# Hymba layer on eight cores: output projection in pieces of 384 and 128 columns, another warm-up, and small copies moved up

## The chip, the cores and the metric

The kernel runs on 8 cores of one Trainium2 chip as one program. The time is device microseconds of the slowest core: every run gives one number, and a kernel's time is the median of its runs. The cores exchange nothing. Each computes 64 of the 512 tokens, and for that the keys and values of all tokens.

## What is computed

One decoder layer with 512 tokens of width 1024. The reference, cut to its skeleton:

```python
h = rmsnorm(x, pre_norm_g)
proj = h @ w_in                       # q, k, v of both mixers, gates, z
kc = silu(blocks(rope(k_cmp)) @ w1k) @ w2k      # compressed keys, values alike
o_a = g[0] * o_cmp + g[1] * o_slc + g[2] * o_win     # mixer A, 8 heads
o_b = dilated_mixture(rope(q_b), rope(k_b), v_b)     # mixer B, 8 heads
mixed = concat([o_a * silu(z_a), o_b * silu(z_b)])
y = mixed @ w_out
out = x + y * rsqrt(mean(y * y) + 1e-6) * post_norm_g
```

## The kernel before

Every engine has an order of work that is written out by hand, and waits for the others on semaphores. The input projection runs over 16 panels of weights, called periods (PERIODS, L55): panels 0 to 7 are the keys and values of mixer A (384 columns for each of two chunks of 128 input rows), 8 to 15 keys and values of mixer B (512 columns). Products are made in a short float format in three parts, high by high, low by high and high by low (main_half, L838, with parts, L809, and three, L803). So each raw panel is split: ScalarE rounds it to w_h (split_high, L362), VectorE subtracts to get w_l (split_low, L546). x is split in the same way, chunk by chunk. Period 16 holds eight tiles of the output weights. Other products (q, z, the hidden layers of the compression, the output projection) are plain fp32 on half of the array's columns, two halves at a time (aux, L874; half_out, L869). All weights are loaded by SP, in the order of TILES (L56), into 12 and then 14 slots; each load waits until its slot is free (load_weights, L292).

**Start.** POOL zeroes some tiles (L349 to L354) and signals zeroed. TensorE then makes WARM_UP products of zeros (L798), waits for the first chunk of x, makes WARM_DATA products of it (L801), whose results nobody reads, and goes to the first chunk's products (first_chunk, L1068: L1074, L1077, L1080, four products each, first for the keys' panel, then for the values'). These wait for x_h from ScalarE (L442) and for w_h from VectorE (L631). After them main_half begins with L827, L831 and L834, at first for the second chunk.

**Middle.** Scores of mixer A go through VectorE (mask, L582), ScalarE (exps, L375: the exponential in place in prob), VectorE (norm, L594), TensorE (transposed, L942: transposes to PSUM bank 2) and ScalarE (read_weights, L380, which copies them to pt, L385). The steps of ScalarE are in one loop over the periods (L469), those of VectorE in another (L698). TensorE's order around the place is: compressed_keys, main_half(9, 1), compressed_scores, scores(0), four qb tiles, scores(1), transposed(0), main_half(10, 0), transposed(1), main_half(10, 1), transposed(2) (L1126 to L1139). transposed(n) waits for n copies (pt_read, L948).

**Tail.** The output projection (project_out, L904) has 64 tokens of 1024 columns, held as two halves of 512 columns on partitions 0 to 63 and 64 to 127. It goes in two pieces of columns (Y_PIECES, L60), each in a PSUM bank of its own: heads 0 to 3, then 4 and 5, then 6 and 7, each time for both pieces. ScalarE squares and sums a piece (L531), TensorE adds the sums of the two halves (L1214), ScalarE takes the root (L533), VectorE the reciprocal (L786), and scales both pieces and adds x (L788). SP stores each (L343).

Of the kernel before, what the change touches and what calls it, by code (L numbers as in the profile page):

```python
# [7 lines left out]
ALU = mybir.AluOpType  # L8
ACT = mybir.ActivationFunctionType
AX = mybir.AxisListType.X  # L10
F32 = mybir.dt.float32
# [3 lines left out]
CORES = 8  # L15
P = 128
# [43 lines left out]
Y_PIECES = [(slice(0, 256), 4), (slice(256, 512), 3)]  # L60
# [24 lines left out]
WARM_UP, WARM_DATA = 5, 3  # L85
# [20 lines left out]
def hymba_kernel(nc, x_first, x_singles, x_pairs, xo, posi, w_narrow, w_wide, w_gate, pos_k, pos_v, w2k_in, w2v_in, post_g,  # L106
                 consts, out):
    ctx = ExitStack()
    with ctx:
# [82 lines left out]
        ssq, ones, eps = sq[:, 2, :], sb("ones", [P, 1]), sb("eps", [P, 1])  # L192
# [98 lines left out]
        def _(sp):  # L291
# [49 lines left out]
            for n, (cols, bank) in enumerate(Y_PIECES):  # L341
                sp.wait_ge(y_done, n + 1)
                sp.dma_start(out[n], y_out[:, cols]).then_inc(y_stored, 16)  # L343
            sp.wait_ge(y_stored, 32)

        @block.gpsimd
        def _(pool):
            G = nc.gpsimd
            G.memset(ones[:, :], 1.0)  # L349
            G.memset(eps[:, :], EPS)  # L350
            G.memset(vbd[:, :], 0.0).then_inc(zeroed, 1)
            G.memset(h1vt[:, :, :, :], 0.0)
            G.memset(kbd_h[:, :], 0.0)
            G.memset(kbd_l[:, :], 0.0).then_inc(zeroed, 1)  # L354

        @block.scalar
        def _(act):
            A = nc.scalar
            act.wait_ge(zeroed, 1)
            A.activation(y_stat[:, 6:7], vbd[:, 0:1], ACT.Copy)  # L360
# [82 lines left out]
            split_high(7)  # L443
            A.activation(y_stat[:, 7:8], eps[:, :], ACT.Sqrt)
# [24 lines left out]
            for p in range(9, 16):  # L469
# [5 lines left out]
                if p < 15:  # L475
                    split_high(p + 1)
                if p == 9:
                    act.wait_ge(c_mm, 1)
                    act.wait_ge(zeroed, 2)
                    for g in range(2):  # L480
                        rows = slice(HD * g, HD * g + HD)
                        last = A.activation(r32(kbd_h[rows, CP * g:CP * g + NB]), ps[rows, 2, NB * g:NB * g + NB], ACT.Copy)
                    last.then_inc(c_hi, 1)
                    exps(0)
                    exps(1)
                    act.wait_ge(cs_shift, 1)
                    A.activation(cs[:, :, :, :], cs[:, :, :, :], ACT.Exp, scale=SCALE).then_inc(cs_exp, 1)
                    exps(2)
                    exps(3)
                    read_weights(0)  # L490
# [38 lines left out]
            for n, (cols, bank) in enumerate(Y_PIECES):  # L529
                act.wait_ge(y_mm, n + 1)  # L530
                A.activation(y_squares[:, cols], ps[:, bank, 0:256], ACT.Square, accum_out=y_stat[:, n:n + 1]).then_inc(y_sq, 1)  # L531
# [4 lines left out]
        def _(dve):  # L536
# [161 lines left out]
            for p in range(9, 16):  # L698
                if p < 15:
                    split_low(p + 1)  # L700
                if p == 9:
# [5 lines left out]
                    last.then_inc(c_done, 1)  # L707
                    dve.wait_ge(m_load, 16)
# [71 lines left out]
            for n, (cols, bank) in enumerate(Y_PIECES):  # L780

                dve.wait_ge(y_sq, n + 1)
                last = V.tensor_tensor(y_out[:, cols], ps[:, bank, 0:256], gpost[:, cols], ALU.mult)
# [8 lines left out]
        def _(pe):  # L792
# [4 lines left out]
            for _ in range(WARM_UP):  # L797
                T.matmul(ps[:, 7, 0:P], vbd[:, :], vbd[:, :], start=True, stop=True)  # L798
# [105 lines left out]
            def project_out(cols, bank, heads):  # L904

                for o in heads:
                    for half in range(2):
                        w = raw_tile(TILES.index(("wo", o)))[:, 512 * half + cols.start:512 * half + cols.stop]
                        last = half_out(half, m_sum[:, o, :], w, ps[:, bank, 0:256], o == 0, o == 7)
                return last  # L910
# [142 lines left out]
            def norm_sum(n):  # L1053

                if n == 0:
                    pe.wait_ge(sq_summed, 1)
# [271 lines left out]
```

## Time and profile before

| | us |
|---|---|
| median of 3 runs | 136.21 |
| the 3 runs | 154.58, 135.25, 136.21 |
| the profiled execution | 135.96 |
| its span, slowest core (core 2) | 134.0 |
| spans of the eight cores | 131.5 to 134.0 |
| busy on core 2: TensorE / VectorE / ScalarE | 128.0 / 67.1 / 63.1 |

The span goes from the first to the last instruction of a core; the 2.0 us around it belong to the execution. Busy times overlap. A row of a timeline gives the start, the time until the last of its instructions ends, and in brackets the idle time of the engine ahead of it with what ended that. One fp32 product gives two records. The ends of TensorE's products are modelled and overlap with the next.

### The profile page before, as it was taken

The page shows a single profiled execution, that of the slowest core. Times are in us where ns is not written, and L with a number is a line of the kernel's source. Part 1 is how long each engine was busy: PE and PEld are TensorE (multiplying, and loading weights), DVE is VectorE, ACT ScalarE, POOL GpSimd, SP SyncE. Part 2 cuts the span into 40 slices and gives each one's busy share as a digit, 9 for nine tenths or more (in the row PEclk, how much of TensorE's full clock was granted, in tenths as well). Part 3 has the DMA queues.
Part 4 walks back from the last instruction along what each step waited for, and adds up shares of the span by engine and source line. Part 5 has one row for each costly group of instructions (what it writes and reads, how often), then busy time and mean ns, then how long its engine had stood idle before and what let it go on. Part 6 is the DMA issues. An engine that isn't in the chain of part 4 may idle for free.

```text
span 134.0 us, 2257 instructions; the slowest of 8 cores (131.5 to 134.0 us)
## 1 busy us (share of the span) xinstructions
PE 128.0 (96%) x884; PEld 104.0 (78%) x884; DVE 67.1 (50%) x177; ACT 63.1 (47%) x123; POOL 0.8 (1%) x10
## 2 busy tenths in 40 slices
PE   6899999999999999999999999999999999999970
PEld 6799999999998776668886666686788667876840
DVE  0548690999136058035546746435936575140122
ACT  4348842977049163233314292454947545406030
POOL 2000000000000000000000000000000000000000
PEclk9999999999999999999999999999999999999998
DMA  3799899999999799999999999780000000003102
GB/s 100 207 292 329 264 333 295 325 341 333 332 317 297 243 300 311 323 319 307 356 352 352 333 338 330 196 319 6 0 0 0 5 0 0 2 0 88 73 0 78
DMA packets 9818, 28.13 MB, mean 210 GB/s; under 512 B 1488, under 2 KB 2768, under 8 KB 9808
## 3 DMA queue, kind: packets, MB, share of 16 engines
q1 hardware_dynamic: 9808, 27.99, 64.9%
q8 instruction: 7, 0.11, 0.4%
q14 instruction: 3, 0.02, 0.1%
HBM read 27.72 MB, written 0.26 MB: 209 GB/s over the span
## 4 chain that ended last, share of the span: by engine, by line
PE 91%; DMA 3%; ACT 2%; DVE 1%; DVEq 0%; issue 0%
PE ps L872 22%; PE ps L827 11%; PE ps L831 11%; PE ps L834 11%; PE ps L805 5%; PE ps L806 4%; PE ps L807 4%; PE ps L970 3%; PE ps L926 3%; PE ps L956 3%; DMA xin<-in_x_first 3%; PE ps L1074 2%; PE ps L1080 1%; PE ps L1077 1%; PE ps L801 1%; PE ps L937 1%
## 5 line engine op out<-in xcount | busy, mean ns | idle before, releaser
L550 DVE TENSOR_TENSOR w_l<-raw,w_h 128x1024 fp32r<-128x1024 f32 (+2 forms) x15 | 15.4, 1027 | 12.5 <-ACT w_h L368 12.4
L827 PE MATMUL ps<-w_h,x_h 128*128 128x384 f32 (+1 forms) x76 | 19.9, 377 | 0.0
L831 PE MATMUL ps<-w_h,x_l 128*128 128x384 f32 (+1 forms) x76 | 18.9, 364 | 0.0
L834 PE MATMUL ps<-w_l,x_h 128*128 128x384 f32 (+1 forms) x76 | 18.9, 364 | 0.0
L368 ACT ACTIVATE w_h<-raw 128x1024 fp32r<-128x1024 f32 (+2 forms) x15 | 13.5, 897 | 6.1 <-PE ps L834 5.3
L834 PEld LDWEIGHTS ps<-w_l,x_h 128*128 128x128 f32 x76 | 13.9, 189 | 1.5
L831 PEld LDWEIGHTS ps<-w_h,x_l 128*128 128x128 f32 x76 | 13.9, 189 | 1.5
L872 PE MATMUL ps<-raw,xs 128*64 128x256 f32 x128 | 14.7, 382 | 0.0
L827 PEld LDWEIGHTS ps<-w_h,x_h 128*128 128x128 f32 x76 | 13.1, 189 | 1.6 <-issue 1.0
L872 PEld LDWEIGHTS ps<-raw,xs 128*64 128x64 f32 x128 | 8.8, 137 | 4.8 <-issue 0.8
L805 PE MATMUL ps<-w_h,x_h 128*128 128x384 f32 (+1 forms) x28 | 10.6, 380 | 0.0
L806 PE MATMUL ps<-w_h,x_l 128*128 128x384 f32 (+1 forms) x28 | 10.1, 361 | 0.0
L807 PE MATMUL ps<-w_l,x_h 128*128 128x384 f32 (+1 forms) x28 | 10.1, 361 | 0.0
L378 ACT ACTIVATE prob<-prob,nmx 128x512 f32<-128x512 f32 x8 | 5.7, 715 | 7.7 <-DVE nmx L591 7.7
L385 ACT ACTIVATE pt<-ps 128x512 f32<-128x512 f32 x8 | 4.8, 598 | 8.3 <-PE ps L956 6.6
L591 DVE CUSTOM_DVE_ANT_0 prob<-ps,cst 128x512 f32<-128x512 f32 x8 | 5.2, 689 | 5.5 <-PE ps L926 5.5
L872 PE MATMUL ps<-raw,m_sum 128*64 128x256 f32 x64 | 7.3, 381 | 0.0
L442 ACT ACTIVATE x_h<-xin 128x512 fp32r<-128x512 f32 x8 | 5.6, 718 | 3.7 <-DMA xin<-in_x_first 1.9
L660 DVE SCALAR_TENSOR_TENSOR x_l<-xin,x_h 128x512 fp32r<-128x512 f32 x8 | 5.8, 748 | 1.8 <-ACT x_h L442 1.8
L872 PEld LDWEIGHTS ps<-raw,m_sum 128*64 128x64 f32 x64 | 4.5, 137 | 2.3 <-issue 0.4
L807 PEld LDWEIGHTS ps<-w_l,x_h 128*128 128x128 f32 x28 | 5.3, 189 | 0.5
L805 PEld LDWEIGHTS ps<-w_h,x_h 128*128 128x128 f32 x28 | 5.3, 189 | 0.4
(187 smaller groups left out, 180.1 us busy)
## 6 DMA issues: line engine op xcount, KB each, us to landing
raw<-in_w_wide SPq DMA_DIRECT2D x36, 512.0 KB, 11.4
raw<-in_w_narrow SPq DMA_DIRECT2D x6, 384.0 KB, 10.1
late_raw<-in_w_wide SPq DMA_DIRECT2D x4, 512.0 KB, 12.5
xin<-in_x_pairs SPq DMA_DIRECT2D x2, 512.0 KB, 10.3
raw<-in_w_narrow SPq DMA_DIRECT2D x4, 192.0 KB, 5.0
xin<-in_x_singles SPq DMA_DIRECT2D x3, 256.0 KB, 6.7
cst<-in_consts SPq DMA_DIRECT2D x1, 480.0 KB, 9.1
xin<-in_x_first SPq DMA_DIRECT2D x1, 260.0 KB, 3.4
```

The source lines that it names most:

```text
L368: A.activation(r32(w_h[:, p % WB, c]), raw_tile(k)[:, c], ACT.Copy).then_inc(w_hi, 1)
L378: A.activation(t, t, ACT.Exp, bias=nmx[:, n:n + 1], scale=-1.0, accum_out=den[:, n:n + 1]).then_inc(p_exp, 1)
L442: A.activation(r32(x_h[:, c, :]), xraw[:, c, :], ACT.Copy, scale=gpre[:, c:c + 1]).then_inc(x_hi, 1)
L550: V.tensor_tensor(r32(w_l[:, p % WB, c]), raw_tile(k)[:, c], w_h[:, p % WB, c], ALU.subtract)\
L660: V.scalar_tensor_tensor(r32(x_l[:, c, :]), xraw[:, c, :], gpre[:, c:c + 1], x_h[:, c, :], ALU.mult, ALU.subtract).then_inc(x_lo, 1)
L805: T.matmul(dst, r32(lh), r32(rh_), start=first, stop=False)
L806: T.matmul(dst, r32(ll), r32(rh_), start=False, stop=False)
L807: return T.matmul(dst, r32(lh), r32(rl), start=False, stop=last)
L827: T.matmul(banks[t], r32(x_h[:, c, tokens]), r32(wh), start=c == 0, stop=False)
L831: T.matmul(banks[t], r32(x_l[:, c, tokens]), r32(wh), start=False, stop=False)
L834: last = T.matmul(banks[t], r32(x_h[:, c, tokens]), r32(wl), start=False, stop=False)
L872: return T.matmul(dst[half, :], lhs, rhs, start=first, stop=last)
```

## The change

It has four parts. The pieces of the output projection are columns 0 to 383 and 384 to 511 of each half, where they were 256 and 256, and the output tensor is (128, 512) for (2, 128, 256), put in order again on the host. The warm-up has six products of zeros and two of x for five and three; the zeros come from a new tile of one column, zeroed first by POOL and read with step 0, and the waits for the other memsets move to where those tiles are used. In period 9, the rounding of panel 10 (ScalarE) and its subtraction (VectorE) go behind the small copies to kbd_h and kbd_l. And read_weights(0) goes ahead of exps(2) and exps(3).

```diff
-Y_PIECES = [(slice(0, 256), 4), (slice(256, 512), 3)]
+Y_PIECES = [(slice(0, 384), 4), (slice(384, 512), 3)]
-WARM_UP, WARM_DATA = 5, 3
+WARM_UP, WARM_DATA = 6, 2
...
-                sp.dma_start(out[n], y_out[:, cols]).then_inc(y_stored, 16)
+                sp.dma_start(out[:, cols], y_out[:, cols]).then_inc(y_stored, 16)
...
             G = nc.gpsimd
+            G.memset(zero[:, :], 0.0).then_inc(zeroed, 1)
             G.memset(ones[:, :], 1.0)
...
-            A.activation(y_stat[:, 6:7], vbd[:, 0:1], ACT.Copy)
+            A.activation(y_stat[:, 6:7], zero[:, :], ACT.Copy)
...
             split_high(7)
+            act.wait_ge(zeroed, 2)
             A.activation(y_stat[:, 7:8], eps[:, :], ACT.Sqrt)
...
-                if p < 15:
+                if p < 15 and p != 9:
                     split_high(p + 1)
                 if p == 9:
                     act.wait_ge(c_mm, 1)
-                    act.wait_ge(zeroed, 2)
+                    act.wait_ge(zeroed, 3)
...
                     last.then_inc(c_hi, 1)
+                    split_high(10)
                     exps(0)
                     exps(1)
                     act.wait_ge(cs_shift, 1)
                     A.activation(cs[:, :, :, :], cs[:, :, :, :], ACT.Exp, scale=SCALE).then_inc(cs_exp, 1)
+                    read_weights(0)
                     exps(2)
                     exps(3)
-                    read_weights(0)
...
-                A.activation(y_squares[:, cols], ps[:, bank, 0:256], ACT.Square, accum_out=y_stat[:, n:n + 1]).then_inc(y_sq, 1)
+                A.activation(y_squares[:, cols], ps[:, bank, 0:cols.stop - cols.start], ACT.Square, accum_out=y_stat[:, n:n + 1]).then_inc(y_sq, 1)
...
-                if p < 15:
+                if p < 15 and p != 9:
                     split_low(p + 1)
...
                     last.then_inc(c_done, 1)
+                    split_low(10)
                     dve.wait_ge(m_load, 16)
...
-                T.matmul(ps[:, 7, 0:P], vbd[:, :], vbd[:, :], start=True, stop=True)
+                T.matmul(ps[:, 7, 0:P], zero[:, 0:1].to_broadcast([P, P]), zero[:, 0:1].to_broadcast([P, P]), start=True,
+                         stop=True)
...
                 if n == 0:
+                    pe.wait_ge(zeroed, 2)
                     pe.wait_ge(sq_summed, 1)
```

TensorE's order at the start, before, from the zero products (L798) to the first products with rounded weights (L1074):

```order
L798 MATMUL ps<-vbd 128x128 [waits zeroed]
L798 MATMUL ps<-vbd 128x128 x4
L801 MATMUL ps<-xin 128x128 [waits x_load0]
L801 MATMUL ps<-xin 128x128 x2
L1074 MATMUL ps<-w_h,x_h 128x384 [waits x_hi,first_key_hi]
L1074 MATMUL ps<-w_h,x_h 128x384 x3
```

and now, where the same lines are L803, L807 and L1081:

```order
L803 MATMUL ps<-zero 128x128 [waits zeroed]
L803 MATMUL ps<-zero 128x128 x5
L807 MATMUL ps<-xin 128x128 [waits x_load0]
L807 MATMUL ps<-xin 128x128
L1081 MATMUL ps<-w_h,x_h 128x384 [waits x_hi,first_key_hi]
L1081 MATMUL ps<-w_h,x_h 128x384 x3
```

One product of x has become one of zeros; what follows is as it was.

ScalarE's order in period 9, before, from the rounding of panel 10 (w_h<-raw) over the copies to kbd_h, the exponentials (prob) and the copy of the first transposes (pt<-ps) to the rounding of panel 11:

```order
L368 ACTIVATE w_h<-raw 128x1024 [waits w_used,w_load4]
L482 ACTIVATE kbd_h<-ps 64x31 [waits zeroed,c_mm]
L482 ACTIVATE kbd_h<-ps 64x31
L378 ACTIVATE prob,den<-prob,nmx 128x512 [waits s_masked] x2
L487 ACTIVATE cs<-cs 128x128 [waits cs_shift]
L378 ACTIVATE prob,den<-prob,nmx 128x512 [waits s_masked] x2
L385 ACTIVATE pt<-ps 128x512 [waits pt_tr]
L373 ACTIVATE stack<-ps,rn 128x256 [waits w_used]
L368 ACTIVATE w_h<-late_raw 128x1024 [waits w_used,w_load13]
```

and now:

```order
L484 ACTIVATE kbd_h<-ps 64x31 [waits zeroed,c_mm]
L484 ACTIVATE kbd_h<-ps 64x31
L369 ACTIVATE w_h<-raw 128x1024 [waits w_used,w_load4]
L379 ACTIVATE prob,den<-prob,nmx 128x512 [waits s_masked] x2
L490 ACTIVATE cs<-cs 128x128 [waits cs_shift]
L386 ACTIVATE pt<-ps 128x512 [waits pt_tr]
L379 ACTIVATE prob,den<-prob,nmx 128x512 [waits s_masked] x2
L374 ACTIVATE stack<-ps,rn 128x256 [waits w_used]
L369 ACTIVATE w_h<-late_raw 128x1024 [waits w_used,w_load13]
```

The rounding of panel 10 stands behind the two copies to kbd_h, and the copy of the first transposes ahead of the second pair of exponentials.

TensorE's order at the end, before, from the product of the last head pair's first piece to the sum over partitions (L1214):

```order
L872 MATMUL ps<-raw,m_sum 64x256 [waits collected]
L872 MATMUL ps<-raw,m_sum 64x256 x7
L1214 MATMUL ps<-y_stat,cst 128x1 [waits y_sq] x2
```

and now:

```order
L878 MATMUL ps<-raw,m_sum 64x384 [waits collected]
L878 MATMUL ps<-raw,m_sum 64x384 x3
L878 MATMUL ps<-raw,m_sum 64x128 x4
L1221 MATMUL ps<-y_stat,cst 128x1 [waits y_sq] x2
```

The eight products of this step are four of 384 columns and four of 128.

## Rows read from the trace of the kernel before

**Rows 1.** The page: shares of the chain of work that ended last.
```profile
PE 91%; DMA 3%; ACT 2%; DVE 1%; DVEq 0%; issue 0%
```

**Rows 2.** The list of cores: span and mean granted clock.
```profile
core 1: 131.5 us, clock 0.999
core 2: 134.0 us, clock 0.997
...
core 5: 133.7 us, clock 0.993
```

**Rows 3.** Timeline of PE, core 2: start us, us, what, [idle before <-releaser].
```profile
1.06 2.50 PE L798 MATMUL ps<-vbd 128*128 128x128 f32 x10 [1.06 <-POOL vbd L351]
4.14 1.65 PE L801 MATMUL ps<-xin 128*128 128x128 f32 x6 [0.57 <-DMA xin<-in_x_first]
5.44 1.63 PE L1074 MATMUL ps<-w_h,x_h 128*128 128x384 f32 x4
6.86 1.48 PE L1077 MATMUL ps<-w_h,x_l 128*128 128x384 f32 x4
8.14 1.48 PE L1080 MATMUL ps<-w_l,x_h 128*128 128x384 f32 x4
...
11.87 0.86 PE L827 MATMUL ps<-w_h,x_h 128*128 128x384 f32 x4
```

**Rows 4.** The same of core 1.
```profile
3.68 1.57 PE L801 MATMUL ps<-xin 128*128 128x128 f32 x6
4.98 0.97 PE L1074 MATMUL ps<-w_h,x_h 128*128 128x384 f32 x4
...
9.26 0.96 PE L827 MATMUL ps<-w_h,x_h 128*128 128x384 f32 x4
```

**Rows 5.** The same of core 5.
```profile
4.07 1.65 PE L801 MATMUL ps<-xin 128*128 128x128 f32 x6 [0.51 <-DMA xin<-in_x_first]
6.10 1.65 PE L1074 MATMUL ps<-w_h,x_h 128*128 128x384 f32 x4 [0.38 <-DVE w_h L631]
...
11.68 0.86 PE L827 MATMUL ps<-w_h,x_h 128*128 128x384 f32 x4
```

**Rows 6.** Timeline of core 2, all engines, 75 to 82 us.
```profile
75.60 0.66 PE L956 MATMUL ps<-cst,prob 128*128 128x128 f32 x4
...
76.43 0.72 ACT L378 ACTIVATE prob<-prob,nmx 128x512 f32<-128x512 f32 x1 [2.61 <-DVE nmx L591]
...
77.49 0.86 PE L834 MATMUL ps<-w_l,x_h 128*128 128x512 f32 x3
...
77.98 0.60 ACT L385 ACTIVATE pt<-ps 128x512 f32<-128x512 f32 x1
...
78.63 0.66 PE L956 MATMUL ps<-cst,prob 128*128 128x128 f32 x4 [0.29 <-ACT pt L385]
...
79.78 0.60 ACT L385 ACTIVATE pt<-ps 128x512 f32<-128x512 f32 x1
...
80.52 0.86 PE L834 MATMUL ps<-w_l,x_h 128*128 128x512 f32 x3
...
81.22 0.60 PE L956 MATMUL ps<-cst,prob 128*128 128x128 f32 x4
```

**Rows 7.** Timeline of POOL, core 2, the kernel's first memsets.
```profile
0.74 0.10 POOL L349 MEMSET ones<- 128x1 f32 x1 [0.29 <-POOLq L1320]
...
0.80 0.21 POOL L351 MEMSET vbd<- 128x128 f32 x1
```

**Rows 8.** Timeline of ACT, core 2, 64 to 68 us.
```profile
64.80 1.05 ACT L368 ACTIVATE w_h<-raw 128x1024 fp32r<-128x1024 f32 x1
67.57 0.40 ACT L482 ACTIVATE kbd_h<-ps 64x31 fp32r<-64x31 f32 x2 [1.72 <-PE ps L1023]
```

**Rows 9.** Timeline of core 2, the tail.
```profile
129.25 0.38 ACT L531 ACTIVATE y_sq_out<-ps 128x256 f32<-128x256 f32 x1 [0.39 <-PE ps L872]
...
130.19 0.26 ACT L533 ACTIVATE y_stat<-ps,eps 128x1 f32<-128x1 f32 x1 [0.47 <-PE ps L1214]
```

More of the change, by code:

```diff
@@ L190, in hymba_kernel @@
         trn, red, tab = (sb(n, [P, 2, 6, NF]) for n in ("trn", "red", "tab"))
-        ssq, ones, eps = sq[:, 2, :], sb("ones", [P, 1]), sb("eps", [P, 1])
+        ssq, ones, eps, zero = sq[:, 2, :], sb("ones", [P, 1]), sb("eps", [P, 1]), sb("zero", [P, 1])
         var, std, rn = sb("var_v", [P, 6]), sb("std_v", [P, 6]), sb("rn", [P, 6])
@@ L782, in _ @@
                 dve.wait_ge(y_sq, n + 1)
-                last = V.tensor_tensor(y_out[:, cols], ps[:, bank, 0:256], gpost[:, cols], ALU.mult)
+                last = V.tensor_tensor(y_out[:, cols], ps[:, bank, 0:cols.stop - cols.start], gpost[:, cols],
+                                       ALU.mult)
             link(last)
@@ L908, in project_out @@
                         w = raw_tile(TILES.index(("wo", o)))[:, 512 * half + cols.start:512 * half + cols.stop]
-                        last = half_out(half, m_sum[:, o, :], w, ps[:, bank, 0:256], o == 0, o == 7)
+                        last = half_out(half, m_sum[:, o, :], w, ps[:, bank, 0:cols.stop - cols.start], o == 0, o == 7)
                 return last
@@ L1321 @@
     args = [nc.dram_tensor(n, v.shape, mybir.dt.from_np(v.dtype), kind="ExternalInput").ap() for n, v in maps[0].items()]
-    args.append(nc.dram_tensor("out", (2, P, 256), F32, kind="ExternalOutput").ap())
+    args.append(nc.dram_tensor("out", (P, 512), F32, kind="ExternalOutput").ap())
     hymba_kernel(nc, *args)
@@ L1325 @@
     out = np.stack([r.results[c]["out"] for c in range(CORES)])
-    out = out.reshape(CORES, 2, 2, OWN, 256).transpose(0, 3, 2, 1, 4)
+    out = out.reshape(CORES, 2, OWN, 512).transpose(0, 2, 1, 3)
     return out.reshape(CORES // 2, 2, OWN, DM).transpose(0, 2, 1, 3).reshape(1, S, DM)
```

## The prediction

> **What bounds the kernel now.** I read the page's chain first: TensorE carries 91% of it, and DMA only 3% [rows 1]. So the end moves by what TensorE waits for or does more slowly, and by the tail behind its last product. Then the list of cores: spans go from 131.5 to 134.0 us though all cores run the same instructions [rows 2]. Where do 2.5 us come from? The timeline of TensorE's first 12 us answers, read core by core. The group to look for is L827, the first products of the third weight panel. It starts at 9.26 on core 1, 11.68 on core 5 and 11.87 on core 2 [rows 3 to 5]. Span less that start is 131.5 - 9.26 = 122.2, 133.7 - 11.68 = 122.0 and 134.0 - 11.87 = 122.1. So all that follows L827's first group costs each of them 122 us, and the slowest core is the one that begins it last.
>
> Within the start, core 1 needs 9.26 - 4.98 = 4.28 us for its six groups of four 384-column products (0.71 each) [rows 4]. Core 2 needs 11.87 - 5.44 = 6.43, and there the distance from one group to the next is 8.14 - 6.86 = 1.28, 320 ns for a product of 384 columns: the 1.2 GHz level, where core 1 is at 2.4 GHz already [rows 3]. What TensorE did before differs too: on core 2 it stood idle for 0.57 us between the zero products (L798) and the x products (L801), on core 5 for 0.51 and then for another 0.38 until its weights were rounded; on core 1 no such wait is listed. Core 5 needs 11.68 - 6.10 = 5.58 for its six groups, between the two.
>
> Last I went along the 122 us for places where TensorE stands. The timeline shows one that another engine causes: the transposes of L956 at 78.63, released by ScalarE's copy of the transposes before (L385, 77.98 for 0.60). That copy sits behind two exponentials, the first at 76.43, while what it copies was finished at 75.60 + 0.66 = 76.26 [rows 6].
>
> **The change, part by part.**
>
> (a) *Start.* POOL now zeroes one column first. Before, vbd was zeroed at 0.80 for 0.21 and TensorE began at 1.06; the new memset takes the place of ones, 0.74 to 0.84 [rows 7], so TensorE may begin at about 0.89, 0.17 earlier (0, if TensorE is not ready itself). The three x products on core 2 took from 4.14 to the start of the next group at 5.44, 1.30 or 0.43 each [rows 3]. A sixth zero product adds those 0.43, so the zero products end 0.43 - 0.17 = 0.26 later, and the idle ahead of x falls from 0.57 to 0.31 on core 2, from 0.51 to 0.25 on core 5. Operands read with step 0 are in no row here; I take them at the same price.
> One x product fewer lets the first group start up to 0.43 earlier where nothing else is awaited: core 2 waits for rounded weights no longer than about 5.0. But on core 5, where the key weights land late (its group at 6.10 was released by VectorE's w_h [rows 5]), it starts when it started before, and the idle ahead of it grows by 0.43, to 0.81. So the edit mends the start of cores like 2 and not that of cores like 5. The slowest core would then be core 5 or its like. The two ends for its L827: six groups at core 1's pace from 6.10, 6.10 + 4.28 = 10.4; six at the low level, 6.10 + 6 x 1.28 = 13.8. The nearest row is core 5 itself, 11.68, with less idle in one place and more in the other. I take 11.68: 11.87 - 11.68 = **0.19 us** gained; 1.5 at one end, -1.9 at the other.
> The Trainium skill, "TensorE: Matmul & The Clock Gate", Part 1, says that the monitor behind the clock runs freely, so that the same kernel shows different numbers of slow products from run to run. By that rule what TensorE did is only half of it, and any one core's rise is drawn anew each time; with eight cores one is usually late. The sum would then be (b) and (c) alone, which is my second rival. The rows of the eight cores agree with it in that the spans scatter; they do not tell a draw from a cause.
>
> (b) *Middle.* ScalarE's copy of the first transposes (read_weights(0)) moves ahead of exponentials 2 and 3. It can run from 76.30 to 76.90, where the first of them is due at 76.43; so they slip by 0.47 at most, and with them norm(1) on VectorE, which transposed(2) needs only at about 80.7. What TensorE saves: before, the transposes ended at 78.63 + 0.66 = 79.29, with the products ahead of them ended at 77.49 + 0.86 = 78.35: 0.94 us. The next transposes, which wait for nobody, end at 81.22 + 0.60 = 81.82 behind products that ended at 80.52 + 0.86 = 81.38: 0.44 us [rows 6]. The gain is **0.50 us**, on every core; 0 if another wait stands there. Who is late next? All that ScalarE does behind the exponentials ends 0.60 - 0.47 = 0.13 earlier, TensorE is 0.50 earlier. The copy of transposed(1), now ended at 79.78 + 0.60 = 80.38, ends at 80.25, and transposed(2) wants it at 81.22 - 0.50 = 80.72 [rows 6]: 0.47 of cover is left.
> The small copies to kbd_h and the rounding of panel 10 change places: now 64.80 for the one of 1.05, 67.57 for the others [rows 8], with ScalarE idle between. Panel 10 is then rounded at about 68.0, 3.2 us later, and TensorE wants it only behind the transposes at 75.60. That idle time hides it, and I cost it at nothing; without this cover it would cost up to 3.2 us. VectorE's split moves with it and frees a raw slot later, on which SP's queue waits; the tile that goes there is an output weight, wanted at the tail, and the one ahead of it in that queue waits for the qb products, which come later still. The new waits for zeroed (TensorE's ahead of norm_sum, ScalarE's ahead of its Sqrt) are for memsets of the first microseconds, and what is queued behind them loses nothing.
>
> (c) *Tail.* The same products, 384 and 128 columns for 256 and 256: TensorE's last product ends where it did. The second square now takes 128 columns: between the 0.26 of a one-column operation and the 0.38 of 256 [rows 9], so 0 to 0.12 less, I take **0.06 us**. The first square (384) ends about when the second may start, which could eat it. VectorE's two last operations take the same columns together either way, but the first piece is stored later and SP's second issue follows it, some 0.1 later, for a second transfer of half the size. I take both as cancelling; range -0.2 to +0.2.
>
> Sum: 0.19 + 0.50 + 0.06 = 0.75. The profiled execution took 135.96 us, with a span of 134.0 and 2.0 around it. 135.96 - 0.75 = **135.2 us**. The median of the runs shown is 136.21, the lowest 135.25; with a slowest core drawn from eight I leave the forecast on the profiled execution's scale.
>
> **The rivals.**
> 1. *Every core's clock is up in time.* For: core 1 shows it, and the idle ahead of x shrinks on all. Against: core 5 gets more idle ahead of their first group. Then L827 starts no later than 10.4, the gain is 1.5 + 0.56, and the time 135.96 - 2.06 = 133.9.
> 2. *The start gains nothing*, since it is drawn and some core is always late: 135.96 - 0.56 = 135.4. It differs from the forecast by a tenth or two and shares its range.
> 3. *The stall moves.* VectorE's norm or ScalarE's later copies end last behind the new order, and the 0.50 come back in part: with 0.19 + 0.25 + 0.06 left, 135.96 - 0.50 = 135.5. For: two exponentials slip by 0.47. Against: the cover of 0.47 above. I take half the gain.
> 4. *Slower: the late core falls to the low level for all six groups.* One product of x fewer leaves core 5 idle for 0.81 right ahead of its real work; if its clock then stays at 1.2 GHz throughout, L827 starts at 13.8, 1.9 later than the slowest now, against 0.56 gained: 135.96 + 1.9 - 0.56 = 137.3. It decides from the point where the slowest L827 starts later than 11.87 + 0.56 = 12.43. For: the gap is the largest in any of these rows. Against: on core 5 the clock rose with 0.38 there.
>
> **How the numbers follow.** Forecast (with its near twin, rival 2) 0.60, of which rival 2 has 0.25; rival 1 0.15; rival 3 0.13; rival 4 0.12. The range reaches down near rival 1 and up to half way between the forecast and rival 4: 134.1 to 136.4. About 2% (2.7 us) is what a measurement can tell from no change. No case here reaches 2.7 us in either direction; what lies past it is a case whose size I have wrong, more likely at the start on the good side. Faster 0.06, within 2% 0.91, slower 0.03.
>
> **What would show each step.** (a) TensorE's first product at about 0.9; idle ahead of the x products at most 0.3; the slowest core's L827 group at 11.4 to 11.9; span less that start 121.5 on every core. Wrong, if late cores are those whose idle ahead of x was short. (b) L385 for the first transposes before the third exponential, no wait ahead of the second transposes, and the same 0.5 between panel 10's and panel 11's products. Wrong, if a wait of like size stands within the next 10 us. (c) From TensorE's last product of L872's to the last VectorE operation the same within 0.1. The prediction falls if span less L827's start isn't 121.5 (then the middle holds something else), or if the slowest core starts L827 before 10.5 or after 12.5.

## The result, and the profile after

The changed kernel took 135.16 us (median of 20 runs), the kernel before 135.84 (20 runs). The ratio is 0.9929, with a 95% interval of 0.9903 to 0.9954: 0.7% faster, and not more than 1%. The forecast was 135.2. In some executions, whatever the kernel, the cores of one die or of both show a lower granted clock and the time is some per cent longer; the ratios, and the averages over executions further down, leave these out, and so the ratio isn't the quotient of the two medians (0.995).

The profiled execution of the changed kernel took 133.60 us, less than the median, because none of its cores is late. The list of cores shows it (span and mean granted clock of each):

```profile
core 0: 131.3 us, clock 0.996
...
core 2: 131.6 us, clock 0.998
core 3: 131.7 us, clock 0.999
...
core 7: 131.0 us, clock 0.991
```

All eight lie within 0.7 us, where before they went from 131.5 to 134.0 [rows 2]. Most other executions look the same but for one core, or two: in 11 of the 20 the time is 135.1 to 135.5, and there the slowest core has 133.1 to 133.5 while most others have 131 to 132. In the 5 executions of 133.5 to 133.9 no core is beyond 131.9. In these 16 executions the kernel's time is thus a floor of about 133.6, plus 1.6 whenever one of eight cores is late (a further one took 134.24, three took 136.1 to 137.1). Of the 20 executions of the kernel before, none took less than 135.07. A profile of one execution can't show how often a core is late.

The start on core 3, the slowest now (timeline of TensorE; L803 and L807 are the products of zeros and of x, L1081 to L1087 the first chunk's, L833 is what was L827):

```profile
0.89 2.93 PE L803 MATMUL ps<-zero 128*128 128x128 f32 x12 [0.89 <-POOL zero L349]
3.72 1.22 PE L807 MATMUL ps<-xin 128*128 128x128 f32 x4
4.63 1.21 PE L1081 MATMUL ps<-w_h,x_h 128*128 128x384 f32 x4
5.68 0.86 PE L1084 MATMUL ps<-w_h,x_l 128*128 128x384 f32 x4
6.37 0.86 PE L1087 MATMUL ps<-w_l,x_h 128*128 128x384 f32 x4
7.77 0.97 PE L1081 MATMUL ps<-w_h,x_h 128*128 128x384 f32 x4 [0.54 <-ACT w_h L428]
...
10.14 0.97 PE L833 MATMUL ps<-w_h,x_h 128*128 128x384 f32 x4
```

The products of zeros begin at 0.89 for 1.06 [rows 3] and twelve records take 2.93 for 2.50 with ten: the zeros read with step 0 cost what the others did. No wait ahead of x is listed. The first chunk runs at the 2.4 GHz level from its second group on (6.37 - 5.68 = 0.69 a group); what keeps core 3 behind is 0.54 of waiting for the rounded value weights. L833 starts at 10.14 here and at 9.43 to 9.92 on the other seven cores, against 9.26 to 11.87 before.

Period 9 on the same core (timeline; L386 is the copy of transposes, L379 the exponential, L962 the transposes):

```profile
73.98 0.66 PE L962 MATMUL ps<-cst,prob 128*128 128x128 f32 x4
...
74.67 0.60 ACT L386 ACTIVATE pt<-ps 128x512 f32<-128x512 f32 x1 [2.47 <-PE ps L962]
...
75.17 0.71 ACT L379 ACTIVATE prob<-prob,nmx 128x512 f32<-128x512 f32 x1
...
75.87 0.86 PE L840 MATMUL ps<-w_l,x_h 128*128 128x512 f32 x3
...
76.57 0.60 PE L962 MATMUL ps<-cst,prob 128*128 128x128 f32 x4
...
79.11 0.60 PE L962 MATMUL ps<-cst,prob 128*128 128x128 f32 x4
```

The copy stands ahead of the exponential and runs while TensorE is in the products of panel 10. The second transposes end at 76.57 + 0.60 = 77.17 behind products that ended at 75.87 + 0.86 = 76.73: 0.44 us, as those at 79.11 and as forecast, for 0.94 before [rows 6]. Span less the start of L833 is 121.5 to 121.7 us on seven cores (131.7 - 10.14 = 121.6 on this one) and 122.1 on core 2 (see the position codes below), against 122.0 to 122.2 before.

The tail on the same core (timeline; L878 are the last products, L534 the squares, L536 the root, L793 VectorE's last operations):

```profile
125.52 1.57 PE L878 MATMUL ps<-raw,m_sum 128*64 128x384 f32 x13
...
126.69 0.49 ACT L534 ACTIVATE y_sq_out<-ps 128x384 f32<-128x384 f32 x1 [5.83 <-PE ps L878]
...
127.17 0.27 ACT L534 ACTIVATE y_sq_out<-ps 128x128 f32<-128x128 f32 x1
...
128.01 0.26 ACT L536 ACTIVATE y_stat<-ps,eps 128x1 f32<-128x1 f32 x1 [0.47 <-PE ps L1221]
...
128.57 0.88 DVE L793 SCALAR_TENSOR_TENSOR y_out<-y_out,y_stat,x_own 128x384 f32<-128x384 f32 x2
```

and of the kernel before, core 2, what stands around [rows 9]:

```profile
126.66 2.55 PE L872 MATMUL ps<-raw,m_sum 128*64 128x256 f32 x22
...
130.75 0.88 DVE L788 SCALAR_TENSOR_TENSOR y_out<-y_out,y_stat,x_own 128x256 f32<-128x256 f32 x2
```

The square of 384 columns takes 0.49 and that of 128 takes 0.27, for 0.38 and 0.38 [rows 9], and the second can only start where the first lets it: 127.17, which is 0.48 behind 126.69 and 0.08 behind the last product's end (125.52 + 1.57 = 127.09), for 0.04 before. The root then starts 0.92 behind that end, for 0.98 before (130.19 - 129.21), and VectorE's last operation ends 2.36 behind it for 2.42. On average over the eight cores both are 0.07 earlier. But from the end of the last products to the end of the span it is 4.71 us on average, and 4.70 before: what the squares save doesn't reach the end of the span.

### The profile page after: what moved, and what is told of

The parts are those of the page before. It is cut to its first block, busy times and chain, and to the rows that moved or that the text cites. A ratio compares the mean times of both kernels' runs of the same rounds, so it can differ in the third digit from the quotient of the medians.

```text
span 131.7 us, 2259 instructions; the slowest of 8 cores (131.0 to 131.7 us)
## 1 busy us (share of the span) xinstructions
PE 126.3 (96%) x884; PEld 101.5 (77%) x884; DVE 66.9 (51%) x177; ACT 62.7 (48%) x123; POOL 0.8 (1%) x11
## 4 chain that ended last, share of the span: by engine, by line
PE 91%; DMA 4%; ACT 1%; SPq 1%; DVE 1%; issue 0%; DVEq 0%
PE ps L878 22%; PE ps L833 12%; PE ps L837 12%; PE ps L840 12%; PE ps L811 5%; PE ps L812 4%; PE ps L813 4%; DMA raw<-in_w_narrow 4%; PE ps L962 3%; PE ps L976 3%; PE ps L932 3%; PE ps L943 1%; PE ps L966 1%; PE ps L986 1%; PE ps L999 1%; PE ps L921 1%
## 5 line engine op out<-in xcount | busy, mean ns | idle before, releaser
L553 DVE TENSOR_TENSOR w_l<-raw,w_h 128x1024 fp32r<-128x1024 f32 (+2 forms) x15 | 15.3, 1027 | 10.8 <-ACT w_h L369 10.8
L833 PE MATMUL ps<-w_h,x_h 128*128 128x384 f32 (+1 forms) x76 | 20.0, 378 | 0.0
L369 ACT ACTIVATE w_h<-raw 128x1024 fp32r<-128x1024 f32 (+2 forms) x15 | 13.4, 896 | 3.5 <-PE ps L840 3.0
L878 PE MATMUL ps<-raw,xs 128*64 128x256 f32 x128 | 14.7, 382 | 0.0
L833 PEld LDWEIGHTS ps<-w_h,x_h 128*128 128x128 f32 x76 | 13.0, 189 | 1.9 <-issue 1.0
L878 PEld LDWEIGHTS ps<-raw,xs 128*64 128x64 f32 x128 | 8.8, 137 | 4.8 <-issue 0.8
L811 PE MATMUL ps<-w_h,x_h 128*128 128x384 f32 (+1 forms) x28 | 10.6, 380 | 0.0
L812 PE MATMUL ps<-w_h,x_l 128*128 128x384 f32 (+1 forms) x28 | 10.1, 361 | 0.0
L813 PE MATMUL ps<-w_l,x_h 128*128 128x384 f32 (+1 forms) x28 | 10.1, 361 | 0.0
L386 ACT ACTIVATE pt<-ps 128x512 f32<-128x512 f32 x8 | 4.8, 596 | 10.6 <-PE ps L962 8.9
L379 ACT ACTIVATE prob<-prob,nmx 128x512 f32<-128x512 f32 x8 | 5.7, 713 | 4.0 <-DVE nmx L594 4.0
L878 PE MATMUL ps<-raw,m_sum 128*64 128x384 f32 (+1 forms) x64 | 7.3, 381 | 0.0
L878 PEld LDWEIGHTS ps<-raw,m_sum 128*64 128x64 f32 x64 | 4.0, 137 | 3.2 <-issue 3.2
## 6 DMA issues: line engine op xcount, KB each, us to landing
raw<-in_w_wide SPq DMA_DIRECT2D x36, 512.0 KB, 11.4
raw<-in_w_narrow SPq DMA_DIRECT2D x6, 384.0 KB, 10.2
late_raw<-in_w_wide SPq DMA_DIRECT2D x4, 512.0 KB, 13.1
```

The lines of the kernel that those rows point to most:

```text
L369: A.activation(r32(w_h[:, p % WB, c]), raw_tile(k)[:, c], ACT.Copy).then_inc(w_hi, 1)
L379: A.activation(t, t, ACT.Exp, bias=nmx[:, n:n + 1], scale=-1.0, accum_out=den[:, n:n + 1]).then_inc(p_exp, 1)
L553: V.tensor_tensor(r32(w_l[:, p % WB, c]), raw_tile(k)[:, c], w_h[:, p % WB, c], ALU.subtract)\
L811: T.matmul(dst, r32(lh), r32(rh_), start=first, stop=False)
L812: T.matmul(dst, r32(ll), r32(rh_), start=False, stop=False)
L813: return T.matmul(dst, r32(lh), r32(rl), start=False, stop=last)
```

## The experiments

All ratios are to the kernel before, run in between on the same chip. "Rest" is span less the start of the L827 group, the figure by which period 9 and the tail can be read apart from the start, core by core.

**The copy of the first transposes moved, alone.**

```diff
                     A.activation(cs[:, :, :, :], cs[:, :, :, :], ACT.Exp, scale=SCALE).then_inc(cs_exp, 1)
+                    read_weights(0)
                     exps(2)
                     exps(3)
-                    read_weights(0)
```

> The kernel before with one edit: ScalarE's copy of the first transposes (read_weights(0)) ahead of exps(2) and exps(3). Theory (the stall is real and goes): span less the start of L827 falls from 122.0 to 121.5 us on every core, no wait of TensorE for ScalarE's pt ahead of the second transposes; time down by 0.5 us, ratio 0.996. Rival (the stall moves): span less start stays within 0.2 of 122.0 and another wait of 0.3 or more is listed between 78 and 90 us.

Rest was 121.5 to 121.7 on all eight cores, 122.0 to 122.2 in the kernel before. TensorE's weight loads no longer waited 0.7 for pt, and no new wait of 0.2 or more was listed behind it. The ratio, 0.9955 (0.988 to 1.003), has the size expected but doesn't exclude zero. The eight cores settle it: the stall is real, goes, and doesn't come back elsewhere.

**The start alone.** The changed kernel with period 9 and the pieces put back.

```diff
-WARM_UP, WARM_DATA = 5, 3
+WARM_UP, WARM_DATA = 6, 2
...
+            G.memset(zero[:, :], 0.0).then_inc(zeroed, 1)
```

> The changed kernel with its order of ScalarE and VectorE in period 9 and its pieces (256 and 256) put back, so that the start alone is changed: zero tile first, six products of zeros and two of x. Theory: span less the start of L827 is 122.0 as in the kernel before; TensorE starts at 0.89; L827's first group starts earlier by some tenths on most cores, the slowest core by 0 to 0.4; time down by 0.1 to 0.4 us, ratio 0.997 to 0.999. Rival (the start carries all of the gain): ratio 0.993 here as in the change. Rival (late clock is drawn anew, no gain): ratio 1.000.

No time from this run can be compared. Its start can be read: L827's group began at 9.3 to 10.1 on all cores. It was run again:

> The changed start alone once more (order of period 9 and pieces as before), since the first such run had no undisturbed times. Theory: span less the start of L827 122.0, with a wait of TensorE for pt of 0.7 by its weight loads; ratio to the kernel before 0.996 to 0.999. Rival (the start carries all of the gain): ratio 0.993. Rival (nothing): 1.000.

The ratio, from five executions, was 1.003 (0.997 to 1.010): no gain, the last of the rivals. But not because the start didn't improve. Seven of the cores began L827's group at 9.4 to 10.7, one at 12.16. Rest was 122.0 to 122.3 on five cores and 122.5, 122.8 and 122.9 on three, and on these three TensorE waited 0.7, 0.9 and 1.1 us for kbd_l. This wait is in no row of the kernel before. What it is, the experiments after this one show.

**The pieces alone.** Y_PIECES, the slices that follow from it and the output tensor.

```diff
-Y_PIECES = [(slice(0, 256), 4), (slice(256, 512), 3)]
+Y_PIECES = [(slice(0, 384), 4), (slice(384, 512), 3)]
```

> The kernel before with the output projection, square, scaling and stores in pieces of 384 and 128 columns and nothing else. Theory: the distance from the root (ScalarE's last operation) to the end of the span changes by less than 0.2 us, the end of the products by less than 0.1; ratio 0.999 to 1.001. Rival (smaller last piece shortens the tail): 0.3 us or more between the last product and the end of the span, ratio 0.998 or less. Rival: 128-column products cost more than half of 256-column ones, and the tail grows by 0.2 us or more.

The root came 0.07 earlier behind the last products on every core, and the tail behind them was 4.65 us on average, within 0.06 of the kernel before, where single cores lie between 4.6 and 4.8; rest was 121.9 to 122.1 on seven cores. No time of it can be compared. The eighth core had a rest of 123.5 and a wait of 1.3 us for kbd_l: the first sight of that wait, in a kernel that has the old order of period 9. The tile of panel 10 had landed late there.

**The small copies ahead of panel 10's rounding, alone.**

```diff
-                if p < 15:
+                if p < 15 and p != 9:
                     split_high(p + 1)
...
                     last.then_inc(c_hi, 1)
+                    split_high(10)
```

(and the same on VectorE with split_low)

> The kernel before with the rounding and subtraction of panel 10 behind the copies to kbd_h and kbd_l in period 9, and nothing else. Theory: hidden altogether, span less the start of L827 122.0 as before, ratio 1.000 within 0.3%. Rival (late split holds a slot or panel 10): a new wait of TensorE for w_h or w_l near 76 us, up to 3 us more. Rival (kbd_l comes earlier and spares TensorE a wait ahead of the compressed scores): 0.1 to 0.3 us less.

The ratio was 0.997 (0.991 to 1.002). No core showed a new wait for w_h or w_l, and on the four whose granted clock was 0.99 or more rest was 122.0, 122.1, 122.3 and 122.4. No wait explains the 0.3 and 0.4 of two of them, but in the changed kernel, which has this order, they aren't there, so the move costs nothing; whether it gains, this run doesn't tell.

**The changed kernel with that order put back.** The inverse of the edit above, on the changed kernel.

> The changed kernel with the rounding and subtraction of panel 10 put back ahead of the copies to kbd_h and kbd_l. Theory (formed on the run with the pieces alone, where one core's weight tile for panel 10 landed late, its rounding held the small copies, and TensorE waited 1.3 us for kbd_l): most cores show span less the start of L827 of 121.5 as in the changed kernel, and one in ten or fewer shows 122.5 to 123.5 with a wait of TensorE for kbd_l; the time rises by 0 to 0.4 us. Rival (that wait was a freak of one run): no such core, time that of the changed kernel within 0.2. First theory of the prediction (hidden altogether): the same as this rival.

Two of eight cores had a rest of 122.9 and 123.6, with waits of 1.7 and 2.1 us of TensorE's weight loads for kbd_l; the other six 121.4 to 121.6. More than the one in ten expected. Core 0 (timeline; L369 is the rounding of panel 10, L484 kbd_h, L552 the subtraction, L707 kbd_l, L809 the first product that needs it):

```profile
66.45 1.06 ACT L369 ACTIVATE w_h<-raw 128x1024 fp32r<-128x1024 f32 x1 [3.64 <-DMA raw<-in_w_wide]
...
66.75 0.85 PE L838 MATMUL ps<-w_l,x_h 128*128 128x512 f32 x3
67.42 0.38 ACT L484 ACTIVATE kbd_h<-ps 64x31 fp32r<-64x31 f32 x2
67.55 1.23 DVE L552 TENSOR_TENSOR w_l<-raw,w_h 128x1024 fp32r<-128x1024 f32 x1 [2.77 <-ACT w_h L369]
68.80 0.39 DVE L707 TENSOR_TENSOR kbd_l<-ps,kbd_h 64x31 fp32r<-64x31 f32 x2
69.25 0.19 PEld L809 LDWEIGHTS ps<-kbd_h,qt_h 128*128 128x128 f32 x1 [2.08 <-DVE kbd_l L707]
```

The last bracketed figure of L369 is the reading: ScalarE stood for 3.64 us waiting for the tile to land, with the small copies queued behind, whose input TensorE had finished by 65.4. VectorE repeats it: kbd_l stands behind the subtraction of the same tile. TensorE was done with its products at 66.75 + 0.85 = 67.60 and started at 69.25. Over all the profiles (without the one with held copies below), counting the cores with a mean granted clock of 0.96 or more, a wait of 0.7 us or more for kbd_l stands on 6 of 42 cores with the old order: on 6 of the 24 of three kernels (pieces alone 1, this one 2, the start again 3), and on none of the 18 of the other three, the kernel before, the moved transposes' copy and the first run of the start. With the new order it stands on none of 52, in seven profiles. By the start it is, among those 42, 5 of 18 cores with the new one and 1 of 24 with the old, counts too small to lean on. No time of this kernel can be compared.
The kernel with the codes moved (below) has the counterpart, a tile that landed late on core 4 with the new order (timeline of ScalarE):

```profile
66.89 0.39 ACT L484 ACTIVATE kbd_h<-ps 64x31 fp32r<-64x31 f32 x2 [2.67 <-PE ps L1029]
68.94 1.06 ACT L369 ACTIVATE w_h<-raw 128x1024 fp32r<-128x1024 f32 x1 [1.66 <-DMA raw<-in_w_wide]
```

kbd_h is written at 66.89, when its input is there, and the tile of panel 10 may land at 68.9: nobody waits for it, and TensorE has no wait for kbd_l.

The profile of the changed kernel with the old order put back also shows what a late core is. Core 7, timeline of TensorE (L805 x, L1079 to L1085 the first chunk, L831 what was L827):

```profile
3.94 1.23 PE L805 MATMUL ps<-xin 128*128 128x128 f32 x4
5.27 1.65 PE L1079 MATMUL ps<-w_h,x_h 128*128 128x384 f32 x4
6.72 1.48 PE L1082 MATMUL ps<-w_h,x_l 128*128 128x384 f32 x4
8.00 1.48 PE L1085 MATMUL ps<-w_l,x_h 128*128 128x384 f32 x4
9.28 1.20 PE L1079 MATMUL ps<-w_h,x_h 128*128 128x384 f32 x4
...
11.70 0.86 PE L831 MATMUL ps<-w_h,x_h 128*128 128x384 f32 x4
```

and core 2 of the same execution:

```profile
4.07 0.89 PE L805 MATMUL ps<-xin 128*128 128x128 f32 x4 [0.25 <-DMA xin<-in_x_first]
5.21 0.96 PE L1079 MATMUL ps<-w_h,x_h 128*128 128x384 f32 x4 [0.25 <-DVE w_h L633]
6.01 0.86 PE L1082 MATMUL ps<-w_h,x_l 128*128 128x384 f32 x4
```

On core 7 the x products began at 3.94, the weight loads waited 0.4 for x and 0.4 for w_h, TensorE itself shows no idle time, and still it needed 1.45, 1.28 and 1.28 us for the first three groups, the 1.2 GHz level. On core 2 x came later and TensorE was idle twice for 0.25, and yet it was at the 2.4 GHz level from the first group on (0.80, 0.70). So the idle time ahead doesn't decide alone. Core 7 ended at 133.2, one of the late cores at the height at which most executions have one.

**Five and three in the changed kernel.**

```diff
-WARM_UP, WARM_DATA = 6, 2
+WARM_UP, WARM_DATA = 5, 3
```

> The changed kernel with five products of zeros and three of x (the zero tile stays, so TensorE still begins at 0.89). Theory (the swap of one x product for one of zeros is what mends the start): the idle ahead of the x products is 0.43 us longer than with six, 0.6 to 0.7 us where x lands at 4.1, the first L827 group starts 0.4 us or more later on such cores, the slowest core's L827 start is 11 us or later, and the time is that of the changed kernel plus 0.3 to 0.8 us. Rival (late weights set the slowest core): same time as the changed kernel, 135.2 within 0.3. Span less the start of L827 stays 121.5 in both.

The idle ahead of x was 0.6 to 0.9 on five cores, L827's group began at 10.2 to 11.4 (9.4 to 10.1 in the changed kernel's profile, 9.3 to 11.3 when it was profiled again), and rest was 121.4 to 121.6. The median was 135.11 us, the ratio 0.996 (0.991 to 1.002). So the swap moves the start by several tenths on the average core, 10.8 for 9.7 and 10.2, as the theory had it; but the median is that of the changed kernel, as the rival had it. The two kernels were not in one comparison, and their difference in time stays open below 0.5 us. The average span of all cores, over the executions, leans to the theory: it is 132.32 here for 132.97 of the kernel before beside it, 0.65 less, and for the changed kernel, in the last comparison, 1.13 less.

**No warm-up at all.** Zero products of each kind.

> The changed kernel without any warm-up product. Theory (what TensorE did ahead decides when the clock rises): the first groups run at 1.28 us each on all cores, the first L827 group starts 2 to 3.5 us later than with the warm-up, and the time is 2 to 3.5 us longer (ratio to the kernel before 1.01 to 1.02). Rival (the rise is drawn from a free-running clock and warm-up does little): L827 starts spread as with the warm-up, time within 0.5 us of the changed kernel.

The ratio was 0.998 (0.995 to 1.002), the median 135.88, 0.8 above the five-and-three kernel beside it, and not 2 to 3.5. L827's group began at 10.35 to 12.36. The first groups do run at 1.28 us, but the rise then comes after two groups on core 1 and after four on core 0, and the first group starts where it does with five and three, 4.6 to 5.6 for 4.7 to 5.6. Both sides of the expectation missed: five and three products are worth 0.8 us by the medians and 0.6 by the averages over executions (135.85 and 135.25).

**The small copies held back.** The old order, with three copies for nobody between the rounding and kbd_h.

```diff
                     split_high(p + 1)
                 if p == 9:
+                    A.activation(prob[:, :, :], x_h[:, 0:4, :], ACT.Copy)
+                    A.activation(pt[:, :, :], x_h[:, 4:8, :], ACT.Copy)
+                    A.activation(kb_sb[:, :, :], x_h[:, 0:3, :], ACT.Copy)
```

> The changed kernel with panel 10's rounding back ahead of the small copies, and between the two three copies on ScalarE that nobody needs (2048, 2048 and 1536 columns of x_h, some 5.4 us), so that kbd_h and kbd_l come late on every core as they do on a single one when a weight tile lands late. Theory (the price of the held copies is TensorE's wait, and beyond some length of it the clock falls too): TensorE waits 2.5 to 3.3 us for kbd_l on all cores; span less the start of L827 is 124 to 125 us; if TensorE comes back at its low level, the groups after the wait run at half pace for a stretch and the figure is 126 or more. Rival (other engines catch up behind the wait and most of it is won back): below 123.

The ratio was 1.047 (1.039 to 1.054), with 142.2 us. TensorE's loads waited 2.9 to 5.4 us, longer than expected on most cores, since late tiles add to the copies, and rest was 125.9 to 129.3, of which the wait alone explains 124.4 to 126.9. The windows of core 6 show the remainder (stretch, its length, busy time of TensorE's products and loads, VectorE, ScalarE and GpSimd with counts, then the granted clock of TensorE, DMA share and GB/s):

```profile
60.00:68.00 8.00, 8.00 (x42) 6.77 (x41) 3.57 (x8) 2.05 (x4) 0.00 (x0) 1.00 1.00 328
68.00:72.00 4.00, 0.69 (x3) 0.21 (x2) 1.15 (x1) 4.00 (x3) 0.00 (x0) 1.00 1.00 342
72.00:74.00 2.00, 0.38 (x2) 0.38 (x3) 0.37 (x2) 1.13 (x3) 0.00 (x0) 0.65 0.99 336
74.00:76.00 2.00, 2.00 (x10) 1.80 (x11) 0.00 (x0) 0.00 (x0) 0.00 (x0) 0.50 0.76 281
76.00:80.00 4.00, 4.00 (x24) 2.01 (x22) 2.90 (x11) 1.77 (x5) 0.00 (x0) 0.57 0.16 58
80.00:84.00 4.00, 4.00 (x31) 2.67 (x28) 1.71 (x6) 0.82 (x2) 0.00 (x0) 1.00 0.66 241
```

After 5 us of standing, TensorE's granted clock is at 0.50, the 1.2 GHz level, through 74 to 76 and for most of 76 to 80. So a wait of this length costs its own time and then half the pace for some 5 us of work. It is so on all eight cores, down to the one with 2.9 us of waiting (2.48 idle). In the trace of the kernel with the old order above, a wait of 2.1 us (TensorE idle for 1.64) left the clock at 1.00.

**Period 9 alone, both edits.** Old start, old pieces.

> The kernel before with both edits of period 9 (small copies ahead of the rounding and subtraction of panel 10; copy of the first transposes ahead of exponentials 2 and 3), old start, old pieces. Theory (period 9 carries the change): span less the start of L827 121.5 on every core and no wait for kbd_l or pt; ratio 0.992 to 0.996, that of the whole change within 0.3%. Rival (the start carries half or more): ratio 0.996 to 0.999, and the whole change beside it 0.3% or more better.

The ratio was 0.995 (0.990 to 0.999), the only single part whose interval excludes zero; the whole change beside it had 0.993 (0.989 to 0.997). Rest was 121.5 to 121.6 on seven cores. The eighth had 126.9, with a wait of 2.3 us for the squares (sq) ahead of norm_sum at 35 us and a low clock behind it, a stall long before period 9, which the next experiment explains. The medians are 135.74 and 135.06, and the intervals of the ratios overlap. The spans of the single cores say more. Their average over the executions was 133.05 us in the kernel before (112 cores), 132.38 with period 9 alone and 131.92 with the whole change (88 cores each), with standard errors of 0.06 to 0.08; the slowest core of an execution averaged 134.2, 133.5 and 133.0. So period 9 brings 0.67, of which 0.50 is the transposes' copy, and the start, since the pieces bring nothing, brings 0.46, each with a standard error of 0.1.

**The position codes moved.** Core 2 of the changed kernel had a rest of 122.1 for the 121.6 of the others. Its chain of waits:

```profile
12.60 15.62 DMA post_v<-in_pos_v
...
28.75 0.95 ACT sq L438
...
29.73 1.24 DVE sq L655
...
33.30 0.80 PE ps L1067 x6
```

A transfer of 8 KB (post_v) issued at 12.6 landed 15.6 us later, and ScalarE's squares, queued behind the copies of these codes, held the sum for which TensorE waited.

The core with a rest of 126.9 in the run before is the same case, only worse. There post_v, issued at 13.1, took 16.9 us to land, and TensorE (timeline, core 4) stood idle for 2.02:

```profile
35.02 1.25 PE L1062 MATMUL ps<-ones,sq 128*128 128x1 f32 x6 [2.02 <-DVE sq L663]
```

Its granted clock was 0.50 from 36 to 42 us. A transfer that came a few us too late thus cost this core 5.4 us.

```diff
-                    for i in range(2):
-                        position_codes(i)
...
             k_high(1)
+            for i in range(2):
+                position_codes(i)
```

> The changed kernel with ScalarE's copies of the position codes moved from between the sine table and the last squares to behind the keys' high part (k_high(1)), so that the squares don't wait for the codes' load. Theory (the 0.5 us that core 2 of the changed kernel lost ahead of norm_sum, with the load of the codes landing 15.6 us after its issue): no core shows more than 121.7 us between L827 and the end, and the time is 0 to 0.2 us below the changed kernel. Rival (the squares are late for another reason): a core with a wait of TensorE for sq remains.

No wait for sq on any core. Seven cores had 121.4 to 121.7; core 4 had 122.2, with a wait for prob (0.4) in another place. The ratio was 0.993 (0.988 to 0.998), the same as that of the changed kernel. The stall isn't in this profile, but neither is it in that of the changed kernel's repetition, and the time shows no gain: that the edit removes it is argued from the order of the queue, not shown.

**The changed kernel again.**

> The changed kernel once more, on the chip of the three others. Theory: ratio 0.993 within 0.3%; cores' spans mostly 131 to 132, and at times one near 133.3 whose groups before L827 run longer at the low level (1.28 us each).

The ratio was 0.9928 (0.989 to 0.997), with rest 121.5 to 121.7 on all cores and spans of 130.9 to 132.9. Core 4, the slowest, got its x only at 4.47, behind an idle of 0.66.

## Why the prediction was right, and where it was wrong

**The time** came out as forecast, 135.16 for 135.2, and (b) is shown. That the two agree so closely is in part luck. The forecast took 0.75 us off 135.96; by the ratio 0.96 us is gained, on a kernel before whose median is 135.84. Of the other terms the start was too small, the tail brought nothing, and the small copies, put at nothing, may have brought something.

**(b) The middle, 0.50: right.** 0.94 us became 0.44, on every core, alone and within the change. No wait took its place: the cover of 0.47 held, and the third rival is out.

**(b) The small copies, costed at nothing: the step that failed.** "That idle time hides it, and I cost it at nothing." That they cost nothing to move is right. That this is all there is to them is not: in the old order they hang on a load. In the profiled execution before, ScalarE's rounding of panel 10 at 64.80 had no wait ahead of it [rows 8], and I took this for how it is. In other executions the tile landed up to 3.6 us after ScalarE was free for it, and TensorE waited 0.7 to 2.1 us for kbd_l. The sign that was in the code is the semaphore of the load ahead of that rounding. How much of the measured 0.7% is owed to it isn't separated: both edits of period 9 together give 0.5% with an interval of 0.1 to 1.0, and the transposes' copy alone 0.4% of the time by its 0.50 us. On the average core it is 0.67 - 0.50 = 0.17 us, with a standard error of 0.1.

**(a) The start, 0.19: too small, and the slowest core not the one named.** TensorE began at 0.89, and the zero products ended at 0.89 + 2.93 = 3.82 for 3.56, the 0.26 that was forecast. That the idle time ahead of x matters is seen when the cores of all profiles are sorted by when their x products began. Where that was from 4.05 to 4.30, L827's group starts at 11.4 on average on the 15 such cores of the five kernels with the old start (10.6 to 12.1), and at 10.1 on the 14 of the seven kernels with six and two (13 of them by 10.9, one at 12.2). Where it was earlier than 4.05, it starts at 9.9 on 22 cores and 10.1 on 41, no gain. The profiles come from several chips, but a difference of more than a microsecond on just the cores that the edit was meant for is hard to explain otherwise.

What failed is the choice of the slowest core. A core whose weights land late does occur as described: on core 6 of the start run again the first group began at 6.06 behind 0.77 of waiting for w_h (0.81 was forecast), and L827 at 12.16. But that is the only one of the 56 to start so late, and the latest L827 start of a profile averages 11.9 over the five kernels with the old start and 11.1 over the seven with six and two: 0.7 for 0.19. The spans of the whole change against period 9 alone show 0.46 of it on the average core and 0.49 on the slowest. Two signs that the prediction named came out against it. The slowest core of the profiled execution started L827 at 10.14, before the 10.5 at which the prediction was to fall, and that of the repetition at 11.31, just short of 11.4 to 11.9. And of the four cores that with six and two started it at 11.2 or later, three had an idle time ahead of x of 0 to 0.25, so once the idle time is short, something else makes a core late.

The start by itself gave no time (1.003), and on the three cores where TensorE waited for kbd_l more than half a microsecond was lost again. An earlier start runs into the loads sooner. That this is where all of it went is argued, not shown: the interval reaches down to 0.997, which is 0.4 us.

**(c) The tail, 0.06: right up to VectorE, nothing at the end.** The second square takes 0.11 less and starts 0.04 later, and the root and VectorE's last operation come 0.07 earlier, as the term had it. The stores were taken as cancelling, and there it is lost: the first is issued 0.06 later on every core, and from the last products to the end of the span it is 4.71 us for 4.70, and 4.65 with the pieces alone. Which of the two stores takes it stays open.

**The rivals.** The first, all cores in time, is true of single executions (133.5 to 133.9 in 5 of 20, 133.9 forecast) and false of the median. The fourth, a core at the low level for all six groups, was not seen; the largest L827 start of the change and its repetition is 11.31, below the 12.43 from which it decides. The second can't be told from the forecast by the one time, but the start does gain: 131.92 for 132.38 on the average core. What speaks for its reason is core 7 above, late with no idle time ahead, beside core 2, in time with more of it. The sentence of the Trainium skill weighed there ("TensorE: Matmul & The Clock Gate", Part 1), that the number of slow products of one kernel differs from run to run, agrees with these two: here it differs from core to core of one execution. But it is not all of it, since six and two, five and three, and no warm-up give L827 starts of 9.7 and 10.2, 10.8, and 11.3 on average, and the old start 10.6 over five profiles.

## What to carry to other kernels

Work that is short and awaited doesn't belong behind an operation that waits for a transfer, even where one profile shows that transfer in time: look at each engine's queue for what stands behind a load's semaphore, and expect it as a stall on some core in some execution. With eight cores and the slowest one counting, read the spans and the start of a fixed group on all of them, and judge an edit behind it by span less that start, which showed 0.5 us on each of eight cores where the times of whole runs couldn't. And a gain ahead of a stage that is fed by transfers may be handed back there, which these runs suggest but don't prove; try it together with what makes that stage indifferent to them. Where the clock of single cores scatters, average the spans of all cores over all executions: that told 0.46 us where the intervals of the ratios overlapped.

## What the runs showed of the hardware

- Late cores come in a step: in 16 of the 20 executions of the changed kernel the slowest core is at 131.5 to 131.9 or at 133.1 to 133.5. In the profile of one at 133.2 the first three groups took 1.45, 1.28 and 1.28 us, for some 0.7 at the higher level.
- TensorE idle for 2.48 to 4.93 us (the eight cores with the held copies) or for 2.02 (core 4 of period 9 alone) was followed by a granted clock of 0.50 for some us of work; idle for 1.64 or less (the six waits for kbd_l) it was not.
- Transfers of 8 KB, issued among large ones, took 15.6 and 16.9 us to land on the two cores that stalled, for 12.7 on core 2 of the kernel before.
- A product whose operands are one column read with step 0 takes what one with full operands takes: 12 records in 2.93 us, 10 in 2.50.
- Output rows of 1536 and 512 bytes for twice 1024 left the tail as it was, 4.71 us for 4.70, though VectorE was done 0.07 us earlier.
